# Cross attention of a transformer block on Trainium2: the product with the memory values in three fp32r passes in place of fp32

**Profiler page.** One profiled execution on the slowest core, in us unless ns is written; L12 is line 12 of the kernel. 1 busy time (PEld: TensorE's weight loads), 2 busy tenths in 40 slices (PEclk: granted clock), 3 DMA queues, 4 the chain that ended last, 5 costly groups with the idle time before them and its releaser, 6 DMA issues.

```text
span 1713.6 us, 23104 instructions
## 1 busy us (share of the span) xinstructions
PE 1696.3 (99%) x8596; PEld 1404.0 (82%) x8596; DVE 992.2 (58%) x1359; ACT 681.6 (40%) x968; POOL 161.2 (9%) x158
## 2 busy tenths in 40 slices
PE   9999999999999999999999999999999999999999
PEld 8888888888887798889888888877778787788887
DVE  5333339987964683566333333457977869844442
ACT  4222231245354464534222223246454545732331
POOL 0000000112004621011000000013021020000000
PEclk9999999999999999999999999999999999999999
DMA  6333337733222344123233334333232232243331
GB/s 215 98 98 98 98 135 234 222 109 118 65 85 64 121 152 151 67 86 112 98 98 98 98 105 141 100 98 107 93 99 89 82 93 86 70 126 105 108 108 64
DMA packets 51477, 188.06 MB, mean 110 GB/s; under 512 B 5776, under 2 KB 6288, under 8 KB 50512
## 3 DMA queue, kind: packets, MB, share of 16 engines
q1 hardware_dynamic: 44640, 161.50, 30.0%
q10 hardware_dynamic: 5184, 16.00, 2.9%
q0 software_dynamic: 1584, 9.60, 1.6%
HBM read 182.89 MB, written 4.19 MB: 109 GB/s over the span
## 4 chain that ended last, share of the span: by engine, by line
PE 91%; DVE 6%; ACT 1%; issue 1%; POOL 0%; DVEq 0%; ACTq 0%; POOLq 0%
PE proj L422 83%; PE aux L1810 1%; PE aux L1797 1%; PE aux L1581 1%; DVE w_lo L414 1%; PE proj L1602 1%; PE aux L1787 1%; DVE y L1967 0%; ACT md L1258 0%; DVE md L1232 0%; DVE qk L1254 0%; PE aux L566 0%; DVE score L1206 0%; PE aux L1790 0%; DVE qk L1253 0%
## 5 line engine op out<-in xcount | busy, mean ns | idle before, releaser
L422 PE MATMUL proj<-a_hi,w_hi 128*128 128x512 f32 (+1 forms) x1576 | 608.5, 386 | 2.4 <-DVE a_lo L909 1.8
L414 DVE TENSOR_TENSOR w_lo<-raw,w_hi 128x1024 fp32r<-128x1024 f32 x300 | 379.7, 1267 | 390.7 <-ACT w_hi L407 383.9
L422 PE MATMUL proj<-a_hi,w_lo 128*128 128x512 f32 (+1 forms) x1576 | 598.4, 380 | 0.0
L422 PE MATMUL proj<-a_lo,w_hi 128*128 128x512 f32 (+1 forms) x1576 | 598.0, 379 | 0.0
L407 ACT ACTIVATE w_hi<-raw 128x1024 fp32r<-128x1024 f32 x300 | 315.3, 1053 | 237.0 <-PE proj L422 175.9
L422 PEld LDWEIGHTS proj<-a_hi,w_hi 128*128 128x128 f32 x1576 | 296.5, 188 | 63.9 <-issue 4.9
L422 PEld LDWEIGHTS proj<-a_lo,w_hi 128*128 128x128 f32 x1576 | 296.7, 188 | 57.4 <-issue 2.9
L422 PEld LDWEIGHTS proj<-a_hi,w_lo 128*128 128x128 f32 x1576 | 296.4, 188 | 56.9
L422 PE MATMUL proj<-hid_hi,w_hi 128*128 128x512 f32 (+1 forms) x374 | 142.6, 381 | 0.0
L422 PE MATMUL proj<-hid_hi,w_lo 128*128 128x512 f32 (+1 forms) x374 | 140.9, 377 | 0.0
L422 PE MATMUL proj<-hid_lo,w_hi 128*128 128x512 f32 (+1 forms) x374 | 140.8, 377 | 0.0
(11 more groups left out here) (362 smaller groups left out, 1984.4 us busy)
## 6 DMA issues: line engine op xcount, KB each, us to landing
raw<-stream SPq DMA_DIRECT2D x303, 512.0 KB, 3.5
ctxk<-ada_in ACTq DMA_DIRECT2D x12, 512.0 KB, 4.4
ctxv<-ada_in ACTq DMA_DIRECT2D x12, 512.0 KB, 4.0
out<-h ACTq DMA_DIRECT2D x7, 256.0 KB, 2.0
h<-x_in SPq DMA_DIRECT2D x3, 512.0 KB, 8.7
btab<-rpb_in POOLq DMA_DIRECT2D x4, 384.0 KB, 3.5
cond_row<-cond_in ACTq DMA_DIRECT2D x1, 1024.0 KB, 5.7
side<-mem_in POOLq DMA_DIRECT2D x1, 1024.0 KB, 5.2
```

What stands on the lines that cost most here:

```text
L414: nc.vector.tensor_tensor(w_lo[:, st.slot], raw[:, st.slot], w_hi[:, st.slot].bitcast(F32), ALU.subtract).then_inc(lo_ready, 1)
L422: mm = nc.tensor.matmul(dst, a, b, start=start and n == 0, stop=stop and n == 2)
```

**Timings so far.**

- median of 3 runs: 1714.63 us (1713.71 to 1715.54)
- profiled execution: 1715.25 us
- its span in the profile: 1713.6 us
- PE busy: 99%
- DVE busy: 58%
- ACT busy: 40%
- cross attention units, first turn to first output strip: 691.5 to 720.3 us

**Computes.**

```
m = layer_norm(mem, mem_g, mem_b)                        # 256 x 1024
q, k, v = h @ wq, m @ wk, m @ wv                         # 4 heads of 256
s = einsum('bthd,bmhd->bhtm', q, k) * 256 ** -0.5
p = softmax(s, axis=-1)
o = einsum('bhtm,bmhd->bthd', p, v).reshape(B, T, 1024)
return o @ wo
```

**Modification.**

`xpt` becomes a pair of fp32r tiles, `xpt_hi` and `xpt_lo`. ACT's copy writes the high part (semaphore a_pt_hi), a new DVE subtraction `turned_lo(u)` writes the low part and raises a_pt. The memory values get `memv_hi` and `memv_lo`, which lie over `side_hi` and `side_lo`: for the first half ACT and DVE split the tile `memv`, for the second they split straight from PSUM, one bank each for t = 0 and 1. The product with the values goes through `product`, three fp32r passes for one fp32 matmul. PE's wait for the second half moves into `values`.

```diff
-            xpt = sb("xpt", [P, 2, MB, M], F32, ph)
+            xpt_hi, xpt_lo = (sb(n, [P, 2, MB, M], F32R, ph) for n in ("xpt_hi", "xpt_lo"))
...
+        memv_hi, memv_lo = (x[:].rearrange("p k t -> p (k t)").rearrange("p (m d) -> p m d", m=MB)
+                            for x in (side_hi, side_lo))
...
                 pe.wait_ge(a_pt, u + 1)
                 g = Nth(G_PV + u)
                 ge(pe, proj_read[g.slot], g.turn)
+                if u == 0:
+                    pe.wait_ge(a_mv_lo, 1)
+                if u == UNITS // 2:
+                    for t in range(MB):
+                        gv = Nth(G_MEMV2 + t)
+                        pe.wait_ge(proj_read[gv.slot], gv.turn + 1)
                 for dk in range(2):
                     for mt in range(MB):
                         at = (2 * (u // 2) + dk) * P
-                        mm = nc.tensor.matmul(proj[:, g.slot, dk * M:(dk + 1) * M], memv[:, mt, at:at + P],
-                                              xpt[:, u % 2, mt], start=(mt == 0), stop=(mt == MB - 1))
+                        mm = product(proj[:, g.slot, dk * M:(dk + 1) * M], memv_hi[:, mt, at:at + P],
+                                     memv_lo[:, mt, at:at + P], xpt_hi[:, u % 2, mt], xpt_lo[:, u % 2, mt], mt == 0,
+                                     mt == MB - 1)
...
-                if u == UNITS // 2 + 1:
-                    for t in range(MB):
-                        gv = Nth(G_MEMV2 + t)
-                        pe.wait_ge(proj_read[gv.slot], gv.turn + 1)
...
+            def turned_lo(u):
+                dve.wait_ge(a_pt_hi, u + 1)
+                nc.vector.tensor_tensor(xpt_lo[:, u % 2].rearrange("p m t -> p (m t)"), aux[:, 2 + u % 2],
+                                        xpt_hi[:, u % 2].rearrange("p m t -> p (m t)").bitcast(F32),
+                                        ALU.subtract).then_inc(a_pt, 1)
...
             dve_only_splits(dve, S_MEMV2, 0, KW)
+            dve.wait_ge(a_mv_hi, 1)
+            nc.vector.tensor_tensor(memv_lo[:, :, :W5], memv[:, :, :W5], memv_hi[:, :, :W5].bitcast(F32),
+                                    ALU.subtract).then_inc(a_mv_lo, 1)
             for u in range(UNITS):
...
                 if u >= 2:
                     take(u - 2)
+                turned_lo(u)
+                if u < MB:
+                    g = Nth(G_MEMV2 + u)
+                    dve.wait_ge(a_mv_hi, u + 2)
+                    nc.vector.tensor_tensor(memv_lo[:, u, W5:], proj[:, g.slot], memv_hi[:, u, W5:].bitcast(F32),
+                                            ALU.subtract).then_inc(proj_read[g.slot], 1)
...
-                nc.scalar.activation(xpt[:, u % 2].rearrange("p m t -> p (m t)"), aux[:, 2 + u % 2],
-                                     ACT.Copy).then_inc(a_pt, 1)
+                nc.scalar.activation(xpt_hi[:, u % 2].rearrange("p m t -> p (m t)"), aux[:, 2 + u % 2],
+                                     ACT.Copy).then_inc(a_pt_hi, 1)
...
             act_only_splits(act, S_MEMV2, 0, KW)
+            for t in range(MB):
+                g = Nth(G_MEMV + t)
+                act.wait_ge(proj_read[g.slot], g.turn + 1)
+            act.wait_ge(strip_done, S_MEMV2 + KW)
+            nc.scalar.activation(memv_hi[:, :, :W5], memv[:, :, :W5], ACT.Copy).then_inc(a_mv_hi, 1)
             for u in range(UNITS):
                 if 2 <= u + 1 < UNITS:
                     exps(u + 1)
                 turned(u)
                 if u == 0:
-                    act_memv_take(act, 1, Nth(S_MEMV2 + KW - 1), G_MEMV2)
+                    for t in range(MB):
+                        nc.scalar.activation(memv_hi[:, t, W5:], proj[:, Nth(G_MEMV2 + t).slot],
+                                             ACT.Copy).then_inc(a_mv_hi, 1)
```

More of the change, by code:

```diff
@@ L319, in hybrid_blocks @@
         mix_raw, mix_hi, mix_lo, mix_lo_pool = (sem(n) for n in ("mix_raw", "mix_hi", "mix_lo", "mix_lo_pool"))
-        a_sc, a_max, a_exp, a_norm, a_tr, a_pt, a_pv, a_hi_s = (
-            sem(n) for n in ("a_sc", "a_max", "a_exp", "a_norm", "a_tr", "a_pt", "a_pv", "a_hi_s"))
+        a_sc, a_max, a_exp, a_norm, a_tr, a_pt_hi, a_pt, a_pv, a_hi_s = (
+            sem(n) for n in ("a_sc", "a_max", "a_exp", "a_norm", "a_tr", "a_pt_hi", "a_pt", "a_pv", "a_hi_s"))
+        a_mv_hi, a_mv_lo = sem("a_mv_hi"), sem("a_mv_lo")
         ck_sq, ck_ms, ck_std, ck_ready = sem("ck_sq"), sem("ck_ms"), sem("ck_std"), sem("ck_ready")
```

**Predicted.** Behind PE at 99%, a DVE chain with 0.05 us slack was taken as the bound. Start 2.57, middle units 2.26, unit 7's turn 0.62, end 0.61 and clock 1.0 gave +7.1 us: median 1721.7, range 1718.6 to 1724.0.

**After the run.** The edit hardly moved the run time (+0.45%).

| | before | changed |
|---|---|---|
| median | 1715.54 us (1713.71 to 1716.45, 5 runs) | 1723.01 us (1721.85 to 1725.46, 5 runs) |
| profiled execution | 1715.25, span 1713.6 | 1725.46, span 1723.4 |
| PE busy | 1696.3 us, 99% | 1697.4 us, 98% |
| first turn to first output strip | 28.8 us | 37.1 us |

The ratio is 1.0045, with a 95% interval of 1.0034 to 1.0056: 7.5 us slower, clear of no change. The forecast was 7.1 us slower, 1721.7.

A forecast was written before the change was run, and what follows sets the result against it.

The forecast's parts named there:

- The slack of 0.05 us behind a PE at 99%: Cross attention units: DVE's chain of maximum and norm nearly as long as PE's 3.90 us turn, leaving PE 0.05 us.
- Part 1, the passes: Values product on PE: 12 fp32r passes of 0.12 us, 1.44 for 1.73 a unit; 2.3 us off if PE set the end.
- Part 2, the ring: Middle units: new 0.61 us DVE subtraction between take and maximum makes turns 4.46 us apart for 3.90; +2.26 over four periods.
- unit 7's turn: Last unit's turn, 3.23 us after unit 6's before: one DVE subtraction more, +0.62 us.
- the end: From unit 7's turn to the output strips: 4.56 us for 3.95, its low part exposed, +0.61 us.
- Part 3, the start: First units: splitting the memory values delays turn(2) from 697.55 to 700.12, +2.57 us, with a 2.9 us PE pause.
- Part 4, the clock: After PE's 2.9 us pause ahead of turn(2): one fall of the granted clock for 3.4 us, +1.0 us, bounds 0 and 1.7.
- the second rival: Clock falls again before unit 7's turn or last values, another 1 to 1.7 us: 1723; low throughout: 1732. Chance 0.15.
- four passes for true fp32: Values product: skill's count, three passes for four, 3.5 us off, 1711.2; given under the PE-bound faster rival, chance 0.05.
- The swing of the clock: Units at 4.46 us: frequent short PE pauses could let the clock swing; cited under the rival of further falls, chance 0.15.

The follow-up runs named there:

- experiment 5: Kernel before plus only the DVE subtraction behind each take, result unread, PE waiting for it; fp32 product, no memory split: 1720.41 us against 1715.26, ratio 1.0031.
- Experiment 4: Changed kernel with the values product back in fp32, high parts alone, all splits and waits kept: 1723.24 us, ratio to before 1.0048.
- experiments 6: Changed kernel with DVE's list as norm(u+1), low part, maximum of u+2, take of u-2, and first-half memory values split on leaving PSUM: 1712.43 us against 1715.86 before.
- experiment 7: Kernel before, fp32 values, with DVE's list reordered to norm(u+1), maximum of u+2, take of u-2: 1714.82 us against 1715.86, ratio 0.9996.
- Experiments 2: Changed kernel with the first half of the memory values split early, as it leaves PSUM, DVE's order in the units untouched: 1720.84 us, ratio to before 1.0033.
- experiment 1: Changed kernel with DVE's low part of the turned probabilities moved ahead of the take: 1719.88 us, ratio to before 1.0029.
- experiment 3: Changed kernel with values(0) computed three times to fill PE's pause: 1723.02 us, then 1722.71 against the changed kernel's 1722.77 on one chip.
- the order alone: Changed kernel with DVE's list as norm(u+1), low part, maximum of u+2, take of u-2, nothing else: 1712.93 us against 1715.26 before, ratio 0.9987.

**Why the prediction came out as it did.**

- **The slack of 0.05 us behind a PE at 99%** was the step on which the rest stood, and it held: 0.61 us more on DVE moved the turns from 3.90 to 4.48 apart, by 0.58, so all but 0.03 of it was exposed (experiment 5). Experiment 4 shows the same from the side of the changed kernel: 0.3 us more of values doesn't move its turns.
- **Part 1, the passes.** 0.12 us a pass was right (697.64 to 698.72 in nine steps). The 2.3 us are there when nothing else sets the turn: 2.1 to 2.4 in experiments 6 and 7.
- **Part 2, the ring.** 4.46 expected, 4.47 measured; unit 7's turn 3.85 expected, 3.88 measured; the end 4.56 expected, 4.69 measured (the low part of unit 7 lands 0.03 later, and the first pass of the last values takes 0.22 and not 0.12).
- **Part 3, the start.** 8.63 us to turn(2) expected, 8.64 measured. Experiments 2 and 6 add that it is a cost of the order too: the early split takes 1.2 us of it away, and the new order takes away all of it, the share of the 128x1024 split included.
- **Part 4, the clock.** This step was not right as put. I counted one fall behind turn(2), with 3.4 us of low clock, at +1.0. The first profile has it there, but for about 6 us, at 2.07; the second has none there and one at unit 7, the place that the second rival named, for 0.4. Of the three profiles with the pause of 2.71 us, two have the low clock behind it (the first one and experiment 1's, at 1.3 us). The five with a shorter or a filled pause there (experiments 2, 4 and 5 and the two of experiment 3) have none. That fits the theory, but so few profiles don't show it, and filling the pause didn't move the median. Over ten executions of the changed kernel the mean granted clock was 0.9978, over 49 of the kernel before 0.9989, over nine of the filled one 0.9982, and over eleven of experiment 7's, which has no wait of PE in its units, also 0.9982. These means hold the fall ahead of the attention as well, so they don't tell what the pauses do. At a granted clock of 0.999 the spans are 1719.7 (3 executions) and 1714.0 (35), 5.7 apart; over all executions the mean spans are 7.2 apart. The difference, 1.5 us, goes with the lower clock by this estimate. By another, 7.2 less the 6.3 of the units without a fall, it is 0.9. Which of the pauses make it stays open.
- **A term not seen.** The time outside the span is 1.6 to 1.7 us in all executions of the kernel before and 1.95 to 2.07 in all of the changed one: 0.4 us that no step had. It is there too in experiments 1, 3, 4 and with the order alone, and it is gone with the early split (1.6 to 1.7). It makes 0.4 of the 1.1 us by which the order alone gains less on the kernel before than the kernel with both. Its cause stays open.
- **The total.** Without the clock the working has 6.05 us, and the units give 6.3. The rest of the 7.5 is 0.4 outside the span, which no step had, and some 0.8 that no experiment ties to one cause, where the working has +1.0 for one fall. That the forecast of 7.1 came so close is in this part luck.

The rule of the Trainium skill named in the forecast, FP8 and Floating Point Precision, "TensorE Precision Notes", on four passes for true fp32, would give 3.5 us for the three passes, an estimate by that page. The runs give 2.1 to 2.4, since a pass of 256 columns takes 0.12 us here and a fourth of the fp32 product 0.108. The swing of the clock of which TensorE: Matmul & The Clock Gate, "A second HAM failure mode: psum-queue depth-cycling" tells didn't set in: with a wait of 0.66 us in each period of 4.47 the granted clock stayed at 1.00 from 708 to 730 in the first profile, and from 692 to 722 in the second, which has its single fall behind the longer wait of 1.79 us at unit 7.

**What to carry to other kernels.**

An engine at 99% can have another chain 0.05 us behind it, and then a faster instruction on it gains nothing until that chain is shortened; add up the ring from one turn to the next on every engine that it crosses before you price a saving. In a list that is worked off in order, idle time has a place: here what was added behind it was paid nearly in full (turns 4.48 apart for 3.90), and what was put ahead of it was nearly free (3.98). And when a split or a cast is added to an engine's list, write the list anew from who waits for each entry: here eight subtractions of 0.6 us cost 5 us in one order, and in another PE doesn't wait for them at all.

**What was not expected of the hardware.**

A pause of PE of 2.71 us was followed by the low clock in one profile of the changed kernel (0.54 from turn(2) to turn(3), 2.07 us) and by full clock in another (1.00), with the same instructions around it. Where the kernels are the same, between 590 and 612, the granted clock is 1.00, 0.92 or 0.84 by the execution. And the time outside the span differs by 0.4 us between kernels whose lists are nearly the same (the new order with and without the early split), with every execution on its side of the gap.
